# Hybrid attention and recurrence trunk: softmax sums read straight from PSUM, and VectorE's order in the recurrent front

## The edit

Four things change. (1) At the end of a group VectorE copies only the half of each bank with the head's output, into the output tile itself; ScalarE takes the logarithm of the sums straight from the other half of each bank, writing to the rows of the output, and then one exponential. The DMAs and their raw tiles are gone, the multiply by the reciprocal is one instruction on 128 rows, and it comes four slots after the group's last scores. A bank is free for the next group when both engines have read it. (2) The output tile has seven buffers for five. (3) The norm of a window's attention output, the output projections and the first MLP products sit in earlier slots; the tail after the last scores has 32 slots of work for 34. (4) In the front VectorE does all gated outputs (rec) and gated inputs (u1) of a window ahead of the four convolutions for the next window, and the forget-gate cumulative sum and its splits come after the scans of windows 0, 1, 2 and 3 instead of after that of window 4.

```diff
 # VectorE, recurrent front, for n in range(6)
                 for c in range(4):
                     ... rec(n - 1, c) ; u1(n, c)
-                    if n + 1 < 5:
+                if n + 1 < 5:
+                    for c in range(4):
                         conv(n + 1, c)
-                if n + 1 < 5:
                     halo(n + 1)
                 ... u2(n, c), scan(n, c)
-                if n == 4:
+                if n == 0:
                     e.wait_ge(*KFA[l, 5])
                     v.tensor_tensor_scan(out=FC, data0=FL, data1=FL, initial=0.0, op0=ALU.add, op1=ALU.max)...
+                if n == 1:
                     ... FP[0] = 8 * FC ; FL = 8 * FC - FP[0]
+                if n == 2:
                     ... FP[1] = FL
+                if n == 3:
                     ... FC = FL - FP[1] ; FP[2] = FC
                 if 1 <= n < 5:
                     recout(n - 1)

 # ScalarE, attention
-                if t - 6 in GEND:
-                    g = GEND[t - 6]
+                if t - 2 in GEND:
+                    g = GEND[t - 2]
                     n = TT[GRP[g][0]][1]
                     ln = LN[g % 2][:, 0:n]
-                    e.wait_ge(*KLS[g % 2][l, g])
-                    act_(out=ln, in_=ln, func=AF.Ln).then_inc(*KLA.up((l, g, 0)))
-                    e.wait_ge(*KLA[l, g, 0])
-                    act_(out=ln, in_=ln, func=AF.Exp, scale=-1.0).then_inc(*KLA.up((l, g, 1)))
+                    ba, bb = ABANK[g]
+                    e.wait_ge(*KOA[l, g])
+                    if g >= 2:
+                        e.wait_ge(*KOD[l, g - 2, 0])
+                    act_(out=ln[0:64], in_=PS[ba][64:128, 0:n], func=AF.Ln).then_inc(*KLA.up((l, g, 0)))
+                    e.wait_ge(*KOP[l, t - 2])
+                    act_(out=ln[64:128], in_=PS[bb][0:64, 0:n], func=AF.Ln).then_inc(*KLA.up((l, g, 1)))
+                    e.wait_ge(*KLA[l, g, 1])
+                    act_(out=ln, in_=ln, func=AF.Exp, scale=-1.0).then_inc(*KLA.up((l, g, 2)))

 # TensorE, values
                         if i == 0 and g >= 2 - ab:
                             e.wait_ge(*KEV[l, g - 2 + ab, 1 - ab])
+                            e.wait_ge(*KLA[l, g - 2 + ab, 1 - ab])

 # VectorE, attention, slot t with t - 2 in GEND
+                    ba, bb = ABANK[g]
+                    ot = OT[:, g % 7]
                     e.wait_ge(*KOA[l, g])
-                    if g >= 2:
-                        e.wait_ge(*KOD[l, g - 2, 0])
-                    v.tensor_copy(out=RAW[g % 2][0][:, 0:n], in_=PS[ABANK[g][0]][:, 0:n])...
+                    if g >= 7:
+                        e.wait_ge(*KND[l, GRP[g - 7][0], 3])
+                    v.tensor_copy(out=ot[0:64, 0:n], in_=PS[ba][0:64, 0:n])...
                     e.wait_ge(*KOP[l, t - 2])
-                    v.tensor_copy(out=RAW[g % 2][1][:, 0:n], in_=PS[ABANK[g][1]][:, 0:n])...
+                    v.tensor_copy(out=ot[64:128, 0:n], in_=PS[bb][64:128, 0:n])...
-                if t - 8 in GEND:
+                if t - 4 in GEND:
...
-                    v.tensor_tensor(out=ot[0:64, 0:n], in0=raw[0][0:64, 0:n], in1=ln[0:64, 0:n], op=ALU.mult)
-                    v.tensor_tensor(out=ot[64:128, 0:n], in0=raw[1][64:128, 0:n], in1=ln[64:128, 0:n], op=ALU.mult)...
+                    v.tensor_tensor(out=ot[:, 0:n], in0=ot[:, 0:n], in1=ln[:, 0:n], op=ALU.mult)...

 # order of slots
-            slots.insert(first[J] + 10, ("n", J + 1, 0, ()))
+            slots.insert(first[J] + 6, ("n", J + 1, 0, ()))
-    for J, a, d, z in ((4, first[3] + 14, 5, first[3] + 55), (3, first[2] + 14, 4, first[2] + 46), (2, first[1] + 14, 2, first[1] + 31)):
+    for J, at, z in ((4, (12, 17, 22, 27, 32, 37, 42, 47), 55), (3, (11, 14, 18, 22, 26, 30, 34, 38), 46),
+                     (2, (11, 13, 15, 18, 20, 22, 24, 26), 31)):
...
+    fill[first[0] + 12] = ("out", 1, 0)
+    fill[first[0] + 14] = ("out", 1, 1)
-    tail = [("out", 1, m) for m in range(8)] + up[0:3] + [("n2", 1)] + up[3:6] + [("out", 0, m) for m in range(8)]
-    tail += up[6:10] + [("n2", 0)] + up[10:16]
+    tail = [("out", 1, m) for m in range(2, 8)] + up[0:2] + [("out", 0, 0), ("out", 0, 1), ("n2", 1)] + [("out", 0, m) for m in range(2, 8)]
+    tail += up[2:6] + [("n2", 0)] + up[6:16]
-        slots.append(("n", 0, 0, ()) if i == 7 else ("gap", 0, 0, ()))
+        slots.append(("n", 0, 0, ()) if i == 4 else ("gap", 0, 0, ()))

 # memory
-    OT = take([128, 5, 512], F32)
-    ASQ = take([128, 4, 512], BF16)
+    OT = take([128, 7, 512], F32)
-    RAW = [[ZT[:, 4 + 2 * i + ab, 0:1024].bitcast(F32) for ab in range(2)] for i in range(2)]
+    ASQ = ZT[:, 4:8, 0:512]
```

More of the change, by code:

```diff
@@ L179, in att_order @@
         if J < 4:
-            slots.insert(first[J] + 10, ("n", J + 1, 0, ()))
+            slots.insert(first[J] + 6, ("n", J + 1, 0, ()))
     end = len(slots)
-    for J, a, d, z in ((4, first[3] + 14, 5, first[3] + 55), (3, first[2] + 14, 4, first[2] + 46), (2, first[1] + 14, 2, first[1] + 31)):
+    for J, at, z in ((4, (12, 17, 22, 27, 32, 37, 42, 47), 55), (3, (11, 14, 18, 22, 26, 30, 34, 38), 46),
+                     (2, (11, 13, 15, 18, 20, 22, 24, 26), 31)):
         for m in range(8):
-            fill[a + d * m] = ("out", J, m)
-        fill[z] = ("n2", J)
+            fill[first[J - 1] + at[m]] = ("out", J, m)
+        fill[first[J - 1] + z] = ("n2", J)
+    fill[first[0] + 12] = ("out", 1, 0)
+    fill[first[0] + 14] = ("out", 1, 1)
     up = [("up",) + k for k in UPS0]
-    tail = [("out", 1, m) for m in range(8)] + up[0:3] + [("n2", 1)] + up[3:6] + [("out", 0, m) for m in range(8)]
-    tail += up[6:10] + [("n2", 0)] + up[10:16]
+    tail = [("out", 1, m) for m in range(2, 8)] + up[0:2] + [("out", 0, 0), ("out", 0, 1), ("n2", 1)] + [("out", 0, m) for m in range(2, 8)]
+    tail += up[2:6] + [("n2", 0)] + up[6:16]
     for i, it in enumerate(tail):
         fill[end + i] = it
-        slots.append(("n", 0, 0, ()) if i == 7 else ("gap", 0, 0, ()))
+        slots.append(("n", 0, 0, ()) if i == 4 else ("gap", 0, 0, ()))
     slots.append(("gap", 0, 0, ()))
@@ L200 @@
 OFILLS = [OFILL[t] for t in sorted(OFILL) if OFILL[t][0] != "up"]
-OBANK = [7 if it[1] > 1 else (7, 5)[k % 2] for k, it in enumerate(OFILLS)]
+OBANK = [7 if it[1] > 1 or it in (("out", 1, 0), ("out", 1, 1)) else (5, 7)[k % 2] for k, it in enumerate(OFILLS)]
 OPREV = [max([i for i in range(k) if OBANK[i] == OBANK[k]], default=None) for k in range(len(OFILLS))]
@@ L404, in build @@
     KEV = C("s_att_ev", [(l, g, k) for l in layers for g in range(20) for k in range(2)])
-    KLS = [C("s_att_sum%d" % i, [(l, g) for l in layers for g in range(20) if g % 2 == i], 32) for i in range(2)]
-    KLA = C("s_att_ln", [(l, g, s) for l in layers for g in range(20) for s in range(2)])
+    KLA = C("s_att_ln", [(l, g, s) for l in layers for g in range(20) for s in range(3)])
     KOD = C("s_att_od", [(l, g, s) for l in layers for g in range(20) for s in range(2)])
@@ L612, in sp @@
             gate_rows(l)
-            for g in range(20):
-                shift(l, g)
             if l + 1 < nl:
@@ L843, in obank @@
                     e.wait_ge(*KEV[l, 18, 1])
+                    e.wait_ge(*KLA[l, 18, 1])
                 elif p is not None and OFILLS[p][0] == "out":
@@ L1324, in attmul @@
                 for c in cs:
-                    x = v.scalar_tensor_tensor(out=ZT[:, c, t0:t0 + n], in0=OT[:, GRP.index((J, c)) % 5, 0:n], scalar=PP[:, 60 + c:61 + c],
+                    x = v.scalar_tensor_tensor(out=ZT[:, c, t0:t0 + n], in0=OT[:, GRP.index((J, c)) % 7, 0:n], scalar=PP[:, 60 + c:61 + c],
                                                in1=ARS[:, 0:n], op0=ALU.mult, op1=ALU.mult)
@@ L1339, in dve @@
                     n = TT[GRP[g][0]][1]
+                    ba, bb = ABANK[g]
+                    ot = OT[:, g % 7]
                     e.wait_ge(*KOA[l, g])
-                    if g >= 2:
-                        e.wait_ge(*KOD[l, g - 2, 0])
-                    v.tensor_copy(out=RAW[g % 2][0][:, 0:n], in_=PS[ABANK[g][0]][:, 0:n]).then_inc(*KEV.up((l, g, 0)))
+                    if g >= 7:
+                        e.wait_ge(*KND[l, GRP[g - 7][0], 3])
+                    v.tensor_copy(out=ot[0:64, 0:n], in_=PS[ba][0:64, 0:n]).then_inc(*KEV.up((l, g, 0)))
                     e.wait_ge(*KOP[l, t - 2])
-                    v.tensor_copy(out=RAW[g % 2][1][:, 0:n], in_=PS[ABANK[g][1]][:, 0:n]).then_inc(*KEV.up((l, g, 1)))
+                    v.tensor_copy(out=ot[64:128, 0:n], in_=PS[bb][64:128, 0:n]).then_inc(*KEV.up((l, g, 1)))
                 if t - 1 in OFILL and OFILL[t - 1][0] == "out":
@@ L1352, in dve @@
                         attmul(ITEMS[t - d][1], (2 * d - 4, 2 * d - 3))
-                if t - 8 in GEND:
-                    g = GEND[t - 8]
+                if t - 4 in GEND:
+                    g = GEND[t - 4]
                     J, p = GRP[g]
                     n = TT[J][1]
-                    raw, ln, ot = RAW[g % 2], LN[g % 2], OT[:, g % 5]
```

(8 more changed lines are left out.)

## The computation

```python
for l in range(DEPTH):                      # 4
    z = rmsnorm(h, attn_norm_g[l])
    q, k, v, f_logit, xr, yr = split(z @ w_in[l])        # 512, 512, 512, 8, 512, 512
    log_f = log_sigmoid(f_logit + b_f[l])
    c = cumsum(log_f, axis=1)                            # 8 heads of 64
    p = softmax(q.k/8 + c[t] - c[s], causal);  attn = p @ v
    xc = causal_depthwise_conv(xr, conv_w[l], conv_b[l]) # width 4
    a, i = gates(xc) ;  hr[t] = a[t]*hr[t-1] + sqrt(1-a^2)*i*xc
    rec = hr * gelu(yr)
    h = h + concat(rmsnorm(attn), rmsnorm(rec)) @ w_out[l]
    z = rmsnorm(h, mlp_norm_g[l])
    h = h + relu(z @ w_up[l])**2 @ w_down[l]             # 1024 -> 4096 -> 1024
return rmsnorm(h, final_g)[:, N_META:]
```

## Baseline

| | |
|---|---|
| three timed runs | 4084.70, 4083.47, 4358.67 us; median 4084.7 |
| profiled execution: time, span of its slowest core | 4087.66 us, 4086.6 us |
| spans of the eight cores | 4065.0 to 4086.6 us |
| mean granted TensorE clock, by core | 0.929 to 0.935 |
| busy: TensorE, VectorE, ScalarE | 3540.4, 1980.4, 1772.2 us (87%, 48%, 43%) |
| chain that ended last, by engine | PE 71%, DVE 10%, ACT 8%, issue 6%, DMA 4% |
| a layer boundary to the next, same instruction | 2030.96 to 3003.44 us, one layer in 972.5 us |
| that layer: front, attention, MLP | about 2042 to 2290, 2290 to 2578, 2578 to 3012 us |

### Its profile

How to read it: one execution, slowest core, us unless ns; L and a number is a source line. 1 busy time by engine, 2 the same in 40 slices (tenths; PEclk the granted TensorE clock), 3 DMA queues, 4 the chain that set the end, 5 groups by cost and what they waited for, 6 DMA issues and landing times.

```text
span 4086.6 us, 58496 instructions; the slowest of 8 cores (4065.0 to 4086.6 us)
## 1 busy us (share of the span) xinstructions
PE 3540.4 (87%) x19864; PEld 1814.4 (44%) x19864; DVE 1980.4 (48%) x3482; ACT 1772.2 (43%) x2889; POOL 216.3 (5%) x274
## 2 busy tenths in 40 slices
PE   6768879999877888999976888999987688899975
PEld 3335434554434444555433543455443344455533
DVE  4652464444663365444566246444366436544444
ACT  4766731112574772111367574111257587211121
POOL 1001000000001000000000100000000000000000
PEclk7889989999988899999988999999998899999986
DMA  8013133322413123223321312333231212323211
GB/s 201 11 17 48 54 78 37 42 37 52 89 16 40 34 65 63 37 37 42 82 43 16 52 54 65 47 40 39 37 104 21 37 36 69 59 37 42 37 31 58
DMA packets 228011, 204.92 MB, mean 50 GB/s; under 512 B 18108, under 2 KB 212156, under 8 KB 223628
## 3 DMA queue, kind: packets, MB, share of 16 engines
q0 software_dynamic: 200640, 97.07, 19.8%
q1 hardware_dynamic: 24204, 70.29, 5.5%
q10 hardware_dynamic: 2880, 33.82, 2.4%
HBM read 238.11 MB, written 43.20 MB: 69 GB/s over the span
## 4 chain that ended last, share of the span: by engine, by line
PE 71%; DVE 10%; ACT 8%; issue 6%; DMA 4%; SPq 0%; DVEq 0%; ACTq 0%
PE ps L911 22%; PE ps L875 21%; PE ps L808 5%; PE ps L687 5%; PE ps L857 4%; PE ps L833 4%; DMA HID<-ZT 3%; PE ps L784 3%; PE ps L740 3%; ACT ARENA L1136 2%; DVE ZT L1200 2%; PE ps L647 1%; DVE ARENA L1234 1%; DMA ARENA<-hin 1%; DVE MR L1396 1%
## 5 line engine op out<-in xcount | busy, mean ns | idle before, releaser
L911 PE MATMUL ps<-HID,WBA 128*128 128x512 bf16 (+2 forms) x5120 | 907.2, 340 | 10.7 <-DVE HID L1333 7.3
L875 PE MATMUL ps<-ZT,WBA 128*128 128x512 bf16 (+2 forms) x5120 | 905.5, 339 | 12.5 <-DVE ZT L1200 12.5
L1114 ACT ACTIVATE ARENA<-ps 128x512 f32<-128x512 f32 (+2 forms) x640 | 318.9, 515 | 1331.2 <-PE ps L875 1324.7
L911 PEld LDWEIGHTS ps<-HID,WBA 128*128 128x128 bf16 x5120 | 468.5, 98 | 446.7 <-issue 20.7
L875 PEld LDWEIGHTS ps<-ZT,WBA 128*128 128x128 bf16 x5120 | 466.6, 98 | 448.4 <-issue 24.7
L1136 ACT ACTIVATE ARENA<-ps 128x768 bf16<-128x768 f32 (+5 forms) x768 | 569.6, 780 | 159.0 <-PE ps L808 88.3
L1333 DVE TENSOR_TENSOR HID<-ARENA 128x512 bf16<-128x512 f32 (+2 forms) x640 | 367.4, 588 | 533.3 <-ACT ARENA L1114 533.3
L1382 DVE TENSOR_TENSOR HQ<-ps,HQ 128x512 f32<-128x512 f32 (+2 forms) x640 | 367.2, 586 | 508.7 <-PE ps L911 507.7
L808 PE MATMUL ps<-HQ 70*128 70x144 bf16 (+5 forms) x1792 | 404.2, 312 | 117.1 <-ACT ARENA L1136 107.0
L740 PE MATMUL ps<-ZT,WBA 128*128 128x512 bf16 (+2 forms) x1280 | 292.7, 387 | 131.4 <-ACT HQ L1021 129.5
L833 PE MATMUL ps<-ARENA,HID 128*128 128x144 bf16 (+5 forms) x1792 | 389.3, 312 | 10.3 <-DVE ZT L1343 10.3
(11 more groups left out here) (114 smaller groups left out, 2814.3 us busy)
## 6 DMA issues: line engine op xcount, KB each, us to landing
WBA<-w_up POOLq DMA_DIRECT2D x64, 512.0 KB, 6.1
WBA<-w_dn POOLq DMA_DIRECT2D x64, 512.0 KB, 5.4
hsp<-HQ SPq DMA_DIRECT2D x12, 2048.0 KB, 7.0
HQ<-hsp ACTq DMA_DIRECT2D x12, 2048.0 KB, 9.1
WBA<-w_in POOLq DMA_DIRECT2D x40, 512.0 KB, 7.9
HID<-ZT SPq DMA_DIRECT2D x96, 128.0 KB, 2.4
ARENA<-hin SPq DMA_DIRECT2D x16, 512.0 KB, 5.6
WBA<-w_out POOLq DMA_DIRECT2D x16, 512.0 KB, 11.0
```

Of the source, the lines that this page charges most:

```text
L875: x = mm_(PS[k % 4][:, 0:n], lhsT=w[:, kc, mm * 128:mm * 128 + 128], rhs=ZT[:, kc, t0:t0 + n], start=(kc == 0), stop=(kc == 7))
L911: x = mm_(PS[4 + k % 4][:, 0:n], lhsT=w[:, kc, mm * 128:mm * 128 + 128], rhs=HID[:, kc, t0:t0 + n], start=(kc == 0), stop=(kc == 7))
L1114: act_(out=RL[k % 4][:, 0:n], in_=PS[k % 4][:, 0:n], func=AF.Relu).then_inc(*KUA.up((l, g, u, mm, ti)))
```

## Measured

New time over old: 0.9737, so faster.

The changed kernel takes 3976.6 us (median of four executions, three of them at 3974.1 to 3977.8) against 4084.1 us before on the same chip. The ratio is 0.9737, 95% interval 0.9715 to 0.9759: 107.5 us less.

What follows compares the result with a forecast made beforehand. It took TensorE's waits for ScalarE, itself waiting for VectorE and DMAs, in each layer's front and attention as the limit. Terms 53 + 16 + 28 = 97 us, so 4085 - 97 = 3988 us, range 3940 to 4040.

Steps and rivals of the forecast that it cites:

- Forget gates: Front: six VectorE instructions ahead of the recurrent output leave the chain when dealt over first tiles; 13.3 us a layer, 53 us.
- Order of gated outputs and convolutions: Front: gated outputs ahead of the convolution let ScalarE's square go earlier; 4 us a layer, 16 us in all.
- the discount: Front: of ScalarE's 8.9 us wait only 4 us a layer counted, convolutions ending about when the recurrence's inputs are wanted.
- Attention: Attention stage: DMA waits vanish, second logarithms are added, earlier division and output products shorten the tail; 7 us a layer, 28 us.
- ScalarE's net gain: Attention: 19.8 us a layer of waits for shifting DMAs vanish against 11 us of added logarithms; net 9 us a layer.
- The cost on ScalarE: Attention: each of 20 head groups gets a second logarithm of 64 rows, about 0.55 us each, 11 us a layer.
- The slot order: Attention: earlier output products, with division four slots after a group, shorten the tail; no size of its own.
- The strongest way to the other side: Attention hold-ups match the DMA wait, late convolutions eat the front's second gain: 4032 us, 1.3% gain; within 2% had 0.35.

## Review

### Why the time came out as predicted, and by another sum

The prediction was 3988 us, range 3940 to 4040, with 62% on faster by over 2%. Measured were 3976.6 us, 2.6% faster. The total and its sign were right. Its three terms were not: one was more than twice too large (53 us for 20), the other two too small (16 us for 42, 28 us for 51), and the errors cancelled. So the close total is in good part luck.

The main cause of the measured gain: in two places, the front of each layer and the end of its attention, TensorE no longer stands behind work that other engines, or the DMAs, finish late. The front gives 65 us over the four layers, the attention 52 us, nearly all of that in the stretch after the last scores (109.0 to 96.1 us a layer), and the MLP nothing (401.47 us in both); these two stages sum to 10 us more than the 107.5 us of the whole, since they are medians over the cores and the rest of the layers is a few us longer. With one part at a time put back, the kernel takes 51 us more for the attention's three changes (direct sums, two more buffers, slot order), 42 us more for the order of gated outputs and convolutions, and 20 us more for the place of the forget gates.

- **Forget gates: predicted 53 us, "nearly certain"; measured 20 us by the time, 24 us by the front.** The prediction took the 13.3 us a layer that VectorE spent on them, just ahead of an output that ScalarE and then TensorE wait for, as gone once they are dealt over windows with idle time on VectorE. That step failed: not all of them left the chain. That VectorE is idle for a third of the time says nothing of the place where they were put. The two of window 3 were put ahead of the recurrent output, for which ScalarE's next gelu waits: its wait there went from 0.5 to 4.3 us, TensorE stood 4.5 us behind it and ran its next two products at half the clock (2.7 for 1.46 us). So 6.3 us a layer were lost there against 12.2 us won at the end. With just these two instructions moved behind the recurrent output the kernel took 3951.1 us in one run, 25 us less than the changed one, and its front was 23 us shorter. Placed like that, dealing them out is worth 47 us in the front, near the 53 us predicted.
- **Order of gated outputs and convolutions: predicted 16 us, measured 42 us by the time, 37 us by the front.** The step that failed was the discount. The wait of 8.9 us a layer of ScalarE's square for the last gated output was rightly found and went to zero; the prediction halved it because the convolutions would end about when the scan's inputs are wanted. They did end later, but into VectorE's own wait for ScalarE, which fell from 19.1 to 9.7 us a layer and was not used up. TensorE's wait for the evictions of q and k fell from 32.5 to 24.8 us a layer. With the old order alone put back both waits were back (9.2 and 32.5 us) and the kernel took 4018.2 us. The measured 9 to 11 us a layer are even more than the undiscounted wait, as TensorE also ran the same products faster: 147.4 us busy in one front for 151.4 us with the old order.
- **Attention: predicted 28 us, measured 51 us.** The term named ScalarE's net gain of 9 us a layer inside the attention slots (19.8 us of waits for the DMAs less 11 us of added logarithms) as the source and the tail as a supplement. It is the other way round. The cost on ScalarE was sized well (37.8 us more busy in all for the 44 us counted; the half-height logarithm takes 0.51 us in the mean for the 0.55 us counted), but in the changed kernel the slots from first to last scores are as long as before (872.5 for 872.9 us over four layers). The gain is in the tail after the last scores, and it has two parts. First, the DMA of the last sums was issued beside the 2 MB reload of the residual, and ScalarE waited 8.9 us for it. With the old attention stage (4032.0 us) and only the reload issued after those sums, ScalarE's two waits there were 2.4 and 2.5 us and the kernel took 30 us less, in one run. With the old stage and no DMA for the sums at all it took 43 us less, its attention 33 us less: 16 us in the slots and 16 us in the tails. Second, the division four slots earlier, with the rest of the direct sums, brought another 24 us (3989.2 to 3964.8 us), all of it in the tail (104.3 to 96.2 us a layer, the slots 862.0 and 861.7 us). The prediction took the 19.8 us of DMA wait as one sum. The one wait of 8.9 us that stood in the tail was worth as much as the other five together (10.9 us in the slots), and what those five were worth, 16 us over the four layers, was for the most part lost again to the new order of slots.
- **The slot order: counted as a help to the tail.** With the old order put back alone the kernel took 3964.8 us, 12 us less than the changed one, with intervals that just overlap. The new order is no help: it makes the slots 11 us longer over the four layers (872.5 for 861.7 us) and leaves the tail as long as it was (96.1 for 96.2 us a layer), though it has 3.5 us of products a layer fewer.
- **The strongest way to the other side** (three ScalarE operations behind an exponential, two engines reading one bank, 4032 us) did not come at that size. TensorE has a new wait of 5.1 us a layer for the first logarithm, but its wait for the exponentials fell from 26.6 to 19.1 us, and VectorE's copies from the shared banks take 0.68 to 0.70 us, as before.

One thing the prediction left out altogether works in both stages: a wait of TensorE costs more than its own length. In the front the granted clock rose from 0.86 to 0.91, in the tail from 0.94 to 0.98, and the same 479 matmuls of a tail were busy 94.7, 92.9 and 89.8 us with the old attention stage, with its reload issued later, and with the direct sums in the old slot order, at a clock of 0.95, 0.97 and 1.00. At the lower of the two levels (1.2 for 2.4 GHz) a product of eight 384-column matmuls took 2.7 us for 1.46. The Trainium skill, page "TensorE: Matmul & The Clock Gate", part 1 on the clock gate, says that the array's clock falls to 1.2 GHz when it idles; this case agrees, with a wait of 4.49 us ahead of the slow products and of 0.71 us ahead of the quick ones.

On the late DMA, the Trainium skill, page "DMA: Bandwidth & Descriptors", section "Issuing engines are not separate DMA queues", says that transfers started by different engines run on the same 16 DMA engines and interleave. The traces agree: the sums went by SyncE's queue and the reload by ScalarE's, and ScalarE waited 8.9 us for the small ones beside the large one and 2.4 us without it. From issue to landing the small ones took 5.5 us in the median of four beside it and 2.3 us without it.

What stays open: how much of the second part of the attention gain is the earlier division and how much the halved copies, the single multiply and the two more buffers, which were not run apart; which of the moved slots costs the 11 us; and how sure the two kernels with one run each are to the last few us.

### What to carry to other kernels

Idle time of an engine that runs in order is not room in general: before moving work into it, look at the instruction that it will stand ahead of, and at who waits for that one. Put side work behind the last instruction of a stretch that another engine waits for. Weigh waits by where they stand: one long DMA wait in a stretch that little overlaps was worth as much here as the five short ones before it, and a large load that can start later should not be issued at the moment when small transfers are on the path. Where several terms of a change are each uncertain, a total that comes out right proves none of them.

### What the runs showed of the hardware

- SBUF to SBUF DMAs of 128 KB, issued in pairs, made ScalarE wait 8.9 us (9.3 us with the changed front) when a 2 MB load was issued on another queue at the same moment, and 2.4 to 2.5 us once that load was moved behind them; they land in 2.3 us then.
- ScalarE's logarithm over 512 columns of SBUF takes 0.63 us for 64 rows (in the kernel without the DMAs of the sums) and for 128, and over 64 rows of a bank 0.59 us; VectorE's copy from a bank takes 0.68 to 0.70 us for 64 rows and for 128. Half the rows save nothing, so one instruction for two is the gain. The logarithm reads rows 64 to 127 of a bank and writes rows 0 to 63 of SBUF, which is what replaced the DMAs.
- The granted clock of a stretch changed with its waits, and enough to change the result: some 5 us of the 12.4 us between the slowest and the fastest of the three tails are matmuls that run faster (94.7 to 89.8 us busy), not waits that are gone.
